# Half-size weight lots in two buffers for GpSimd's sums, stored by GpSimd's own DMA

## What was changed

A lot is half as large: 64 lots of 512 KB each instead of 32 of 1 MB, in two buffers that alternate. One or two SyncE transfers load a lot, GpSimd runs four operations of 128x256 on it, and then GpSimd itself starts one DMA that stores the whole buffer of 4 KB per partition. SyncE's queue issues one lot's load before each unit's load and one behind it, and each waits for the store of the lot two before. The scratch tensor has another layout, so that a sum's load in the MLP stage takes four runs of 1 KB per partition instead of one of 4 KB. Two pairs of semaphores are shared to make room for new ones (not shown).

```diff
         z_in = self.z_out
-        SETS = 4 * NFC
-        prep = [self.at("ff_piece", [P, 512], F32, self.mem.spare + n * 2048) for n in range(4)]
+        SETS = 8 * NFC
+        prep = [self.at(f"ff_prep{n}", [P, 1024], F32, self.mem.spare + n * 4096) for n in range(2)]
         assert self.mem.spare + 8192 <= self.mem.xn
-        self.ff_sums = nc.dram_tensor("ff_sums", [NFC, 8, P, D], F32).ap()
-        prep_in, prep_out, before_prep = z_in[1], z_in[0], 32
-        prep_made, = self.sems("prep_made")
-        up_view = w_up[0].rearrange("(k p) c -> p k c", p=P)
+        self.ff_sums = nc.dram_tensor("ff_sums", [NFC, 2, 4, P, 1024], F32).ap()
+        prep_in = z_in
+        is_down = lambda n: n // 4 % 2
+        in_after = lambda n: 32 + sum(32 if is_down(m) else 16 for m in range(n % 2, n + 1, 2))
+        prep_made, sums_out0, sums_out1 = self.sems("prep_made", "sums_out0", "sums_out1")
+        sums_out = (sums_out0, sums_out1)
+        self.sums_stored = [(sums_out[n], 16 * (SETS // 2)) for n in range(2)]
         down_view = w_down[0].rearrange("(k p) d -> p k d", p=P)
...
         def prep_load(sp, n):
-            c, down, half = n // 4, n // 2 % 2, n % 2
-            if n:
-                sp.wait_ge(prep_out, before_prep + 64 * n)
+            c, down, q = n // 8, n // 4 % 2, n % 4
+            half, part = divmod(q, 2)
+            buf = prep[n % 2]
+            if n < 2:
+                sp.wait_ge(self.rule.wx_done, H)
+                sp.wait_ge(prep_in[n], 32)
             else:
-                sp.wait_ge(self.rule.wx_done, H)
-                for f in range(2):
-                    sp.wait_ge(z_in[f], before_prep)
-            for j, piece in enumerate(prep):
-                row, col = divmod(j, 2)
-                if down:
-                    sp.dma_start(piece[:, :], down_view[:, 4 * c + 2 * row + half, col * 512:(col + 1) * 512]
-                                 ).then_inc(prep_in, 16)
-                else:
-                    k, at = 4 * col + 2 * half, c * FC + row * 256
-                    sp.dma_start(piece[:, :].rearrange("p (k c) -> p k c", c=256), up_view[:, k:k + 2, at:at + 256]
-                                 ).then_inc(prep_in, 16)
-
-        def prep_store(sp, n):
-            c, down, half = n // 4, n // 2 % 2, n % 2
-            sp.wait_ge(prep_made, 4 * n + 4)
-            for piece, j in zip(prep, (0, 2, 3, 1) if down else (1, 3, 2, 0)):
-                sp.dma_start(self.ff_sums[c, 4 * down + j, :, half * 512:(half + 1) * 512], piece[:, :]
-                             ).then_inc(prep_out, 16)
+                sp.wait_ge(sums_out[n % 2], 16 * (n // 2))
+            if down:
+                for row in range(2):
+                    src = down_view[:, 4 * c + 2 * row + half, :].rearrange("p (h x) -> p h x", x=512)
+                    sp.dma_start(buf[:, row * 512:(row + 1) * 512].rearrange("p (h x) -> p h x", x=256),
+                                 src[:, :, part * 256:(part + 1) * 256]).then_inc(prep_in[n % 2], 16)
+            else:
+                src = w_up[0].rearrange("(h k p) c -> p h k c", p=P, k=4)
+                sp.dma_start(buf[:, :].rearrange("p (h c) -> p h c", c=512),
+                             src[:, :, q, c * FC:(c + 1) * FC]).then_inc(prep_in[n % 2], 16)
 
         def prep_sums(pool, n):
-            p11, p12, p21, p22 = [piece[:, :] for piece in prep]
+            c, down, q = n // 8, n // 4 % 2, n % 4
+            buf = prep[n % 2]
+            quarter = [buf[:, x * 256:(x + 1) * 256] for x in range(4)]
             tensor = nc.gpsimd.tensor_tensor
-            pool.wait_ge(prep_in, before_prep + 64 * n + 64)
-            if n // 2 % 2:
+            pool.wait_ge(prep_in[n % 2], in_after(n))
+            if down:
+                p11, p12, p21, p22 = quarter
                 tensor(p11, p12, p11, ALU.subtract).then_inc(prep_made, 1)
                 pool.wait_ge(prep_made, 4 * n + 1)
                 tensor(p12, p22, p12, ALU.subtract).then_inc(prep_made, 1)
...
                 pool.wait_ge(prep_made, 4 * n + 3)
                 tensor(p21, p21, p22, ALU.subtract).then_inc(prep_made, 1)
             else:
+                p11, p21, p12, p22 = quarter
                 tensor(p22, p21, p22, ALU.add).then_inc(prep_made, 1)
                 pool.wait_ge(prep_made, 4 * n + 1)
                 tensor(p21, p11, p21, ALU.subtract).then_inc(prep_made, 1)
...
                 tensor(p11, p22, p11, ALU.subtract).then_inc(prep_made, 1)
                 pool.wait_ge(prep_made, 4 * n + 3)
                 tensor(p12, p12, p11, ALU.subtract).then_inc(prep_made, 1)
+            pool.wait_ge(prep_made, 4 * n + 4)
+            nc.gpsimd.dma_start(self.ff_sums[c, down, q], buf[:, :]).then_inc(sums_out[n % 2], 16)
 
         def sync(sp):
 
...
             for f in range(H):
                 sp.dma_start(z_gate[:, f, :], self.z_store[f]).then_inc(z_in[f], 16)
             for u in range(3, NU):
+                if u < 3 + SETS // 2:
+                    prep_load(sp, 2 * u - 6)
                 load(sp, u)
-                if u >= 4:
-                    prep_store(sp, u - 4)
-                if u < 3 + SETS:
-                    prep_load(sp, u - 3)
+                if u < 3 + SETS // 2:
+                    prep_load(sp, 2 * u - 5)
                 if u == unit_of["ya", 0] + 1:
                     sp.wait_ge(dve_evac, evac[nth[unit_of["ga", 0], "tails", 0]])
                     sp.dma_start(a_prompt.rearrange("l b t c -> (l b t) c"), back[0:2, :]).then_inc(tails_stored, 16)
                     sp.dma_start(a_sample.rearrange("l s t c -> (l s t) c"), back[2:18, :]).then_inc(tails_stored, 16)
             sp.wait_ge(tails_stored, 32)
-            sp.wait_ge(prep_out, before_prep + 64 * SETS)
             closing.sync(sp)
 
         def gpsimd(pool):
...
         squeezed_units = (("B11", "T1", "T2", "B21", "T3", "B22", "T4"),
                           ("B11", "T1", "T2", "B21", "T3", "B22", "B12", "T4"))
 
+        SUM_AT = {"S1": 3, "S2": 0, "S3": 1, "S4": 2, "T1": 0, "T2": 3, "T3": 1, "T4": 2}
+
         two = lambda *names: [(n, x) for n in names for x in range(2)]
         PIECES = (two("B11", "T1", "T2", "B21", "T3", "B22", "T4"),
                   two("B11", "T1") + [("mid", 0)] + two("T2", "B21") + [("mid", 1)] + two("T3", "B22") +
...
                 else:
-                    sp.dma_start(raw[:, :], self.ff_sums[c, 4 * (name[0] == "T") + int(name[1]) - 1]).then_inc(ready, 16)
+                    kind, at = int(name[0] == "T"), SUM_AT[name] * 256
+                    sp.dma_start(raw[:, :].rearrange("p (q c) -> p q c", c=256),
+                                 self.ff_sums[c, kind].rearrange("q p c -> p q c")[:, :, at:at + 256]).then_inc(ready, 16)
 
             for n in range(4):
                 load_wo(n)
+            load_wo(4)
+            for moved, count in self.sums_stored:
+                sp.wait_ge(moved, count)
             sp.dma_start(gain2[:, :], norm2_g.to_broadcast([P, D])).then_inc(gain_in, 16)
-            for n in range(4, NU):
+            for n in range(5, NU):
                 load_wo(n)
             sp.wait_ge(mix_lo, KD)
             for r in range(RT):
```

More of the change, by code:

```diff
@@ L1649, in middle @@
         z_in = self.z_out
-        SETS = 4 * NFC
-        prep = [self.at("ff_piece", [P, 512], F32, self.mem.spare + n * 2048) for n in range(4)]
+        SETS = 8 * NFC
+        prep = [self.at(f"ff_prep{n}", [P, 1024], F32, self.mem.spare + n * 4096) for n in range(2)]
         assert self.mem.spare + 8192 <= self.mem.xn
-        self.ff_sums = nc.dram_tensor("ff_sums", [NFC, 8, P, D], F32).ap()
-        prep_in, prep_out, before_prep = z_in[1], z_in[0], 32
-        prep_made, = self.sems("prep_made")
-        up_view = w_up[0].rearrange("(k p) c -> p k c", p=P)
+        self.ff_sums = nc.dram_tensor("ff_sums", [NFC, 2, 4, P, 1024], F32).ap()
[5 more added lines that the diff above has]
+        self.sums_stored = [(sums_out[n], 16 * (SETS // 2)) for n in range(2)]
         down_view = w_down[0].rearrange("(k p) d -> p k d", p=P)
-        hi_done, lo_done, third_done, act_evac, dve_evac, o_mul, o_hi, o_lo = self.sems(
-            "hi_done", "lo_done", "third_done", "act_evac", "dve_evac", "o_mul", "o_hi", "o_lo")
+        hi_done, lo_done, third_done, act_evac, dve_evac, o_mul = self.sems(
+            "hi_done", "lo_done", "third_done", "act_evac", "dve_evac", "o_mul")
+        o_hi, o_lo = self.o_halves
         cleared, hist, conv, a_hi, a_lo, summed, tails_turned, tails_stored = self.sems(
@@ L2136, in close @@
             "hi_done", "lo_done", "t_made", "x_rounded", "x_split")
-        kept_squared, form_sum = self.sems("kept_squared", "form_sum")
+        self.o_halves = kept_squared, form_sum = self.sems("o_hi_then_kept_squared", "o_lo_then_form_sum")
         prod, kept, joined, relu_sq, a_hi_done, a_lo_done, down_done, summed = self.sems(
@@ L2318, in round_form @@
                 if name[0] == "s":
```

(10 more changed lines are left out.)

## The program it belongs to

```python
xn   = rmsnorm(x, norm1_g)
proj = xn @ w_in                      # columns B_a | C_a | x_a | q k v | z | beta | alpha | gate_a | gate_b
y_a  = (b_a * causal_conv(c_a * x_a)) @ w_a_out
y_b  = delta_rule_output @ w_b_out
mixed = sigmoid(gate_a) * y_a + sigmoid(gate_b) * y_b
h    = x + mixed @ w_o
y    = h + square(relu(rmsnorm(h, norm2_g) @ w_up)) @ w_down
```

## The kernel as it stood

| what | value |
|---|---|
| time, median of 3 runs | 1861.92 us (1854.69 to 2106.57) |
| the profiled execution: time, span | 1858.25 us, 1856.4 us |
| TensorE busy | 1738.7 us, 94% of the span |
| VectorE, ScalarE, GpSimd busy | 57%, 34%, 17% |
| chain that ended last, by engine | PE 47%, DMA 14%, GpSimd 11%, VectorE 8%, SyncE's queue 5% |
| 462 to 680 us: PE busy, granted clock, DMA share | 192.56 of 218 us, 0.93, 0.47 |
| 760 to 1004 us: PE busy, granted clock, DMA share | 200.66 of 244 us, 0.90, 0.47 |
| 1140 to 1450 us: PE busy, granted clock, DMA share | 307.75 of 310 us, 1.00, 0.56 |
| landing of a scratch unit of 512 KB, median | 3.8 us (x116) |
| landing of a w_up unit of 512 KB in runs of 1 KB, median | 3.8 us (x48) |

### Its profile

One profiled execution on the slowest core, in us unless ns is written; L12 is line 12 of the kernel. 1 busy time (PEld: TensorE's weight loads), 2 busy tenths in 40 slices (PEclk: granted clock), 3 DMA queues, 4 the chain that ended last, 5 costly groups with the idle time before them and its releaser, 6 DMA issues.

```text
span 1856.4 us, 25467 instructions
## 1 busy us (share of the span) xinstructions
PE 1738.7 (94%) x10401; PEld 1626.7 (88%) x10401; DVE 1056.9 (57%) x1433; ACT 627.5 (34%) x1118; POOL 317.4 (17%) x237
## 2 busy tenths in 40 slices
PE   6999999999998788877888999999999999999998
PEld 6999989998998788877887788889998999999997
DVE  5576457665111132221114437798888987788886
ACT  5222235443110111011103224445555544444444
POOL 1000034441332333333322002000000300000001
PEclk9999999999999899988999999999999999999999
DMA  5111120004444445544454403456665355555453
GB/s 184 35 35 46 52 71 2 2 24 128 150 165 163 143 151 166 170 138 158 159 167 163 181 2 124 147 185 190 189 186 173 120 162 170 166 163 157 154 156 135
DMA packets 171439, 242.91 MB, mean 131 GB/s; under 512 B 10778, under 2 KB 109799, under 8 KB 171324
## 3 DMA queue, kind: packets, MB, share of 16 engines
q1 hardware_dynamic: 171324, 241.28, 40.8%
HBM read 198.05 MB, written 43.19 MB: 130 GB/s over the span
## 4 chain that ended last, share of the span: by engine, by line
PE 47%; DMA 14%; POOL 11%; DVE 8%; SPq 5%; issue 2%; ACT 1%; DVEq 0%; POOLq 0%; ACTq 0%
PE ps L2867 17%; PE ps L2896 13%; PE ps L2810 5%; DMA ff_sums<-ff_piece 5%; DMA ff_piece<-in_w_down 4%; DMA ff_piece<-in_w_up 4%; PE ps L2879 3%; SPq L1751 2%; PE ps L1383 2%; POOL ff_piece L1763 2%; POOL ff_piece L1771 2%; PE ps L1406 1%; POOL ff_piece L1773 1%; DVE w_lo L2508 1%; SPq L1744 1%
## 5 line engine op out<-in xcount | busy, mean ns | idle before, releaser
L2508 DVE TENSOR_TENSOR w_lo<-ff_raw,w_hi 128x1024 fp32r<-128x1024 f32 x222 | 272.8, 1235 | 72.5 <-ACT w_hi L2272 72.5
L1962 PE MATMUL ps<-xn_hi,g_hi 128*128 128x384 f32 x672 | 237.6, 354 | 62.5 <-DVE g_lo L1726 32.2
L2272 ACT CAST w_hi<-ff_raw 128x1024 fp32r<-128x1024 f32 x222 | 230.6, 1051 | 175.5 <-PE ps L2896 122.5
L1726 DVE TENSOR_TENSOR g_lo<-g_raw,g_hi 128x1024 fp32r<-128x1024 f32 x36 | 49.6, 1377 | 409.4 <-ACT g_hi L1716 409.4
L1962 PE MATMUL ps<-xn_lo,g_hi 128*128 128x384 f32 x672 | 234.7, 349 | 0.0
L1962 PE MATMUL ps<-xn_hi,g_lo 128*128 128x384 f32 x672 | 233.9, 348 | 0.0
L2867 PE MATMUL ps<-x_half,w_hi 128*128 128x320 f32 (+1 forms) x832 | 194.0, 303 | 0.5 <-ACT hid L2309 0.5
L1962 PEld LDWEIGHTS ps<-xn_hi,g_hi 128*128 128x128 f32 x672 | 134.4, 200 | 67.5 <-issue 35.6
L1716 ACT CAST g_hi<-g_raw 128x1024 fp32r<-128x1024 f32 x36 | 37.7, 1049 | 456.5 <-DMA g_raw<-in_w_in 351.8
L2867 PE MATMUL ps<-x_half,w_lo 128*128 128x320 f32 (+1 forms) x512 | 154.9, 302 | 0.0
L2867 PEld LDWEIGHTS ps<-x_half,w_hi 128*128 128x128 f32 x832 | 142.2, 189 | 1.8 <-issue 0.9
(11 more groups left out here) (342 smaller groups left out, 3735.3 us busy)
## 6 DMA issues: line engine op xcount, KB each, us to landing
ff_raw<-ff_sums SPq DMA_DIRECT2D x116, 512.0 KB, 3.8
ff_sums<-ff_piece SPq DMA_DIRECT2D x128, 256.0 KB, 2.5
ff_raw<-in_w_down SPq DMA_DIRECT2D x58, 512.0 KB, 4.2
ff_raw<-in_w_up SPq DMA_DIRECT2D x48, 512.0 KB, 3.8
ff_piece<-in_w_up SPq DMA_DIRECT2D x64, 256.0 KB, 3.6
ff_piece<-in_w_down SPq DMA_DIRECT2D x64, 256.0 KB, 3.5
g_raw<-in_w_in SPq DMA_DIRECT2D x28, 512.0 KB, 5.8
w_raw<-in_w_in SPq DMA_DIRECT2D x16, 512.0 KB, 3.9
```

Of the source, the lines that this page charges most:

```text
L1726: nc.vector.tensor_tensor(lo[:, u % 3, :], raws[u if u < 3 else 3 + u % 3][:, :], hi[:, u % 3, :].bitcast(F32), ALU.subtract).then_inc(lo_ ...
L1962: last = nc.tensor.matmul(ps[:, ORDER[n % 8], 0:NW], a[:, u % 3, w], x[:, c, rows_of(g)], start=(c == 0 and m == 0), stop=(c == ks - 1 and ...
L2272: nc.scalar.copy(hi[slot(t, j)][:, :], raw_of(t, j)).then_inc(hi_done, 1)
L2508: nc.vector.tensor_tensor(lo[s][:, :], raw_of(t, j), hi[s][:, :].bitcast(F32), ALU.subtract).then_inc(lo_done, 1)
```

## Forecast, written ahead of the run

The prediction took TensorE to bound the changed middle stage: 422 us of matmuls plus 46 us of remaining waits, near 468 us, above the lots' 435 us. The stretch falls 74 us from 542 us, giving 1788 us, range 1760 to 1832 us.

## Timing with the edit

The edit saved 6.6% of the run time.

| | before | after |
|---|---|---|
| time, median | 1859.22 us | 1735.74 us (1734.15 to 1738.58, 4 runs) |
| ratio, 95% interval | | 0.9345 (0.9316 to 0.9374) |
| profiled span, granted TensorE clock | 1856.4 us, 0.968 | 1732.4 us, 0.994 |
| first matmul with a w_in unit | 440.8 us | 437.2 us |
| first matmul with w_o, behind the middle stage | 1013.5 us | 895.3 us |

One run of the kernel before, at 2106.57 us, was far slower than its other three and is left out of the ratio, though the median counts it. The kernel is 6.5% faster. Nearly all of it comes from the middle stage: from its first matmul to the first one with w_o, 1013.5 - 440.8 = 572.7 us became 895.3 - 437.2 = 458.1 us, 114.6 us less.

A forecast was written before the change was run, and what follows sets the result against it.

The forecast's parts named there:

- The bound: From 462 to 1004 us: serial lots, loads 16.55 us apart, take about 530 of 542 us; TensorE gets one unit per lot.
- The new loop: Each buffer's half-lot loop after the change: issue 1, load 4.7, sums 3.9, store about 4, together 13.6 us; 32 steps 435 us.
- TensorE's matmuls: Middle stage, 462 to 1004 us: 3 x (632 + 179) matmuls at full clock, 0.173 us apart, make 422 us.
- The waits that were to stay: TensorE's middle-stage waits for PSUM's readers, 19.0 + 11.2 + 16.1 = 46 us, claimed to remain after the change.
- TensorE's floor: Least time TensorE needs for the middle stage: 422 us of matmuls and 46 us of waits, near 468 us.
- 74 us: Forecast gain in the middle stage: the stretch falls from 542 to about 468 us.
- the stretch that the prediction looked at: The middle stage from 462 to 1004 us, 542 us long, forecast to fall to about 468 us.
- the lots' 435 us: Middle stage after the change: 32 steps of the 13.6 us loop, claimed to lie under TensorE's floor of 468 us.
- The MLP stage: The MLP should keep its time, since loads in runs of 1 KB landed as fast as those of 4 KB.
- The way to a slower kernel: If GpSimd's store takes 9 us, not 4: loops 18.6 us, stretch 595 us, kernel about 1915 us; chance of slower 0.05.

## Review

### Why the prediction had the direction right and the gain too small

The main cause of the gain: in the kernel before, the sums of weight blocks were made in 32 serial rounds of load, GpSimd and store, 16.9 us each, and everything behind them waited. With half lots in two buffers the same amount takes 13.1 us, and 32 x 3.8 = 122 us is nearly all of the 124.0 us by which the span fell. In other runs, too, the span followed the pace: with half lots in one buffer, 21.6 us for the same amount, it grew by 141 us; with two buffers but the store on SyncE's queue, 14.4 us, it fell by 85 us. A run without any lots took 1723.38 us, 12.4 us less than the changed kernel, so little more is to be had from their pace. That the place of w_in's loads behind the lots was not the limit by itself is shown by a run of the kernel before in which they and two small stores of convolution tails went by ScalarE's queue, out of the lots' way: TensorE had finished the stage by about 886 us, then idled 120.2 us until w_o's weights came behind the last lot, and the kernel took 1851.78 us against 1851.54 us. In that run w_o's loads and the MLP still waited for the last lot; what it would bring to let w_o's loads pass the lots too, without faster lots, stays open.

- **The bound (right).** The prediction read from the chain of waits that the lots follow one another every 16.55 us and that TensorE gets one unit per lot. The spacing of the stores gives 16.9 us.
- **The new loop (right in size, in part by luck).** It was put at 13.6 us: 1 us of issue, 4.7 us of load, 3.9 us for the sums and 4 us for the store. Measured were 13.1 us, with a median of 4.4 us from the store's start to its landing. A half lot's loop alone took 10.8 us in a run with one buffer in place of two, and what two take from each other makes up the rest, for which the sum had no term: its parts were too long for a loop alone by about as much. In that run GpSimd's store of 512 KB landed in a median of 2.9 us. The Trainium skill, "DMA: Bandwidth & Descriptors", section "Anatomy of one DMA — SWDGE (gpsimd) path", fits such a transfer as 2.0 us plus its bytes at 436 GB/s, an estimate of 3.2 us; the trace agrees within 0.3 us for a store with no second lot beside it, and not for the changed kernel's 4.4 us.
- **TensorE's matmuls (right).** 422 us at full clock was the sum from spacing and count. In a run without any lots, 2437 matmuls filled 422.00 us.
- **The waits that were to stay (wrong).** This is the step that failed: "the waits for PSUM's readers, 19.0 + 11.2 + 16.1 = 46 us, stay", which made TensorE's floor 468 us. In the changed kernel 5.0 us are left, and without lots none. The 46 us were late weights too. ScalarE and VectorE run in order, and both have their work on the weight of unit u + 2 (the rounding, the rest) ahead of the reading of unit u's PSUM. When the weight of unit u + 2 is late, the readers of unit u stand behind it, and TensorE is shown as waiting for them.

The trace of the kernel before shows this, one engine further on. ScalarE, timeline near 875 us (start, us, engine, operation, idle before and who ended it):

```profile
875.58 1.04 ACT L1716 CAST g_hi<-g_raw 128x1024 fp32r<-128x1024 f32 x1 [14.62 <-DMA g_raw<-in_w_in]
```

VectorE, same place:

```profile
876.66 1.71 DVE L1726 TENSOR_TENSOR g_lo<-g_raw,g_hi 128x1024 fp32r<-128x1024 f32 x1 [15.59 <-ACT g_hi L1716]
878.29 1.47 DVE L1860 SCALAR_TENSOR_TENSOR c_sb<-th,ps 128x384 f32<-128x384 f32 x3
```

TensorE, same place:

```profile
878.89 0.69 PE L1962 MATMUL ps<-xn_hi,g_hi 128*128 128x384 f32 x1 [5.58 <-DVE c_sb L1860]
```

The wait is booked on c_sb, but c_sb follows g_lo without a pause, g_lo had idled 15.59 us for ScalarE, and ScalarE 14.62 us for the load of w_in. In the run of the kernel before with w_in's loads and the tail stores on ScalarE's queue the lots were as slow, 17.1 us each, and there TensorE's waits in the stage were 0.9 us: the readers had never been the limit.

- **The rest of the difference.** Predicted were 74 us. The 46 us that went to 5 add 41. The waits of the first w_o products, 4.9 + 2.2 = 7.1 us before and none after, were outside the stretch that the prediction looked at; the change issues the first five w_o loads without the wait for the last store, which no run took by itself. The stage also began 3.6 us earlier, ahead of anything that the change touches; the kernel before by itself varied between 1847.1 and 1859.52 us in nine runs, so this may be chance. Together 126 us, against a measured 124.0 us. The 46 us alone would not have done it: without them the prediction's larger term would have been the lots' 435 us, and the kernel about 1755 us. At 13.1 us the lots took 419 us.
- **The MLP stage (right).** The sums now arrive in runs of 1 KB instead of 4 KB, and the loads landed in 3.7 us against 3.8.
- **The way to a slower kernel (did not happen).** It needed a store by GpSimd of 9 us instead of 4; the median was 4.4 us, and the slowest of the 64 took 9.1 us. GpSimd's store does cost more than SyncE's where nothing runs beside it: with only the store moved to GpSimd and full lots kept in one set, the kernel took 1886.18 us, 1.76% more than before. With two buffers the sign turns: GpSimd's store is worth 36 us against SyncE's (1735.74 against 1771.63 us; 43 us by their ratios to the kernel before, 0.9345 and 0.9577, since that kernel, too, was faster in the second series). With SyncE's store a third of the stores started 0.5 to 4.0 us after their sums, held in SyncE's queue behind loads and their waits, and the median landing was 5.5 us instead of 4.4.

### What to carry to other kernels

Before an idle time is counted as belonging to a stage, follow it one engine further: if the reader that is named ran directly behind an operation that had itself waited, the wait belongs to what that one waited for, and it goes when the late thing comes in time. A serial loop of load, work and store in one buffer is worth cutting into two half-size buffers only if both run at once: here the half loop cost 10.8 us against 16.9 us for the full one, so half lots in one buffer, stored by GpSimd, lost 147 us and the pair gained 124 us. Freeing some of the work behind a slow loop in a queue gains nothing as long as later work still waits for that loop's end, as w_o's loads and the MLP did here.

### What the runs showed of the hardware

- TensorE's granted clock in the middle stage was 0.91 before, with 80 us of gaps, 0.83 with one buffer and longer gaps, 0.99 after the change and 1.00 without lots. 1.0 is the level of 2.4 GHz and 0.5 that of 1.2 GHz, and a value between them is a mean over both. In the run with w_in's loads and the tail stores on ScalarE's queue, the stretch from 880 to 1004 us, in nearly all of which TensorE idled, was granted 0.54. In the kernel before, the first matmul behind the gap of 5.58 us took 0.69 us where 0.33 us is usual. Of the 542 - 422 = 120 us that the middle stage lost before, the gaps make 80 us; TensorE was busy for 461.56 us, so about 40 us are matmuls that took longer.
- A GpSimd operation of 128x256 took about 0.73 us by itself and up to 1.8 us beside a VectorE operation with two SBUF inputs, which slowed as well (1.63 us each here, against a mean of 1.434 us in the run without lots). GpSimd and VectorE in the changed kernel near 620 us (timeline):

```profile
619.11 1.58 POOL L1769 TENSOR_TENSOR ff_prep<-ff_prep 128x256 f32<-128x256 f32 x1 [3.17 <-DMA ff_prep<-in_w_up]
620.76 1.75 POOL L1771 TENSOR_TENSOR ff_prep<-ff_prep 128x256 f32<-128x256 f32 x1
622.59 0.73 POOL L1773 TENSOR_TENSOR ff_prep<-ff_prep 128x256 f32<-128x256 f32 x1
...
618.65 3.26 DVE L1884 SCALAR_TENSOR_TENSOR acc_a<-pre_a,vec,acc_a 128x1168 f32<-128x1168 f32 x2
```

The first two overlapped VectorE's pair on acc_a, the third came behind it. In the changed kernel 26 of the 256 GpSimd operations took over 1.2 us, and all 26 overlapped a VectorE operation with two SBUF inputs. The Trainium skill, "SBUF — State Buffer", section "Who interferes with whom", says that a VectorE instruction with two SBUF inputs contends with a GpSimd instruction that reads SBUF; this trace agrees, with 1.58 and 1.75 us against 0.73.
